# One row buffer and one shared room in SBUF for both layers, with the next layer's input weights loaded in the combine

**Trace summary.** One profiled execution on the slowest core, in us unless ns is written; L12 is line 12 of the kernel. 1 busy time (PEld: TensorE's weight loads), 2 busy tenths in 40 slices (PEclk: granted clock), 3 DMA queues, 4 the chain that ended last, 5 costly groups with the idle time before them and its releaser, 6 DMA issues. The chain is left out here.

```text
span 3450.1 us, 33831 instructions
## 1 busy us (share of the span) xinstructions
PE 3227.6 (94%) x11241; PEld 1688.1 (49%) x11241; DVE 1146.7 (33%) x2497; ACT 671.5 (19%) x1244; POOL 673.9 (20%) x895
## 2 busy tenths in 40 slices
PE   8999999899998999999999779789999999999995
PEld 4445434754446544444445335554464545444442
DVE  0013333665434522122222455841463212212114
ACT  1002444276401111111111011220010111111110
POOL 0011343111100022222222006510001222222220
PEclk9999999599998999999999889899999999999997
DMA  3010300000212289999999543120215999999993
GB/s 124 25 45 10 122 0 27 12 1 1 87 67 90 111 319 339 348 347 344 338 350 341 193 128 54 64 111 25 88 57 216 348 346 342 342 352 332 345 316 107
DMA packets 162801, 622.44 MB, mean 180 GB/s; under 512 B 44613, under 2 KB 59781, under 8 KB 112005
## 3 DMA queue, kind: packets, MB, share of 16 engines
q1 hardware_dynamic: 123860, 515.83, 39.8%
q0 software_dynamic: 38832, 105.19, 11.6%
HBM read 559.64 MB, written 97.52 MB: 190 GB/s over the span
## 5 line engine op out<-in xcount | busy, mean ns | idle before, releaser
L1896 PE MATMUL m0e_ps<-m_w,m0e_xT 128*128 128x512 f32 x1024 | 461.8, 594 | 0.2 <-DMA m_w<-in_l_w_up 0.2
L1896 PE MATMUL m1e_ps<-m_w,m1e_xT 128*128 128x512 f32 x1024 | 461.5, 594 | 0.0
L1896 PEld LDWEIGHTS m0e_ps<-m_w,m0e_xT 128*128 128x128 f32 x1024 | 186.0, 192 | 185.8 <-issue 185.4
L1896 PEld LDWEIGHTS m1e_ps<-m_w,m1e_xT 128*128 128x128 f32 x1024 | 186.0, 192 | 185.2 <-issue 185.2
L1275 POOL DMA_INDIRECT m_work<-h,m_idx x128 | 133.4, 1042 | 626.2 <-DVE m_idx L1272 594.3
L1919 PE MATMUL m1e_ps<-m_w,m1e_aT 128*128 128x512 f32 x512 | 230.2, 592 | 1.0 <-DVE m1e_aT L2000 1.0
L1919 PE MATMUL m0e_ps<-m_w,m0e_aT 128*128 128x512 f32 x512 | 230.2, 592 | 1.0 <-DVE m0e_aT L2000 1.0
L306 PE MATMUL proj_ps_mm<-proj_w,proj_xT 128*128 128x512 f32 (+1 forms) x512 | 198.8, 544 | 0.0
L1919 PEld LDWEIGHTS m1e_ps<-m_w,m1e_aT 128*128 128x128 f32 x512 | 97.2, 190 | 123.1 <-issue 123.1
L1919 PEld LDWEIGHTS m0e_ps<-m_w,m0e_aT 128*128 128x128 f32 x512 | 97.2, 190 | 123.1 <-issue 123.1
L306 PEld LDWEIGHTS proj_ps_mm<-proj_w,proj_xT 128*128 128x128 f32 x512 | 95.6, 190 | 90.3 <-issue 85.1
(11 more groups left out here) (561 smaller groups left out, 4787.1 us busy)
## 6 DMA issues: line engine op xcount, KB each, us to landing
m_w<-in_l_w_gate SPq DMA_DIRECT2D x130, 1024.0 KB, 7.6
m_w<-in_l_w_up SPq DMA_DIRECT2D x130, 1024.0 KB, 15.2
m_w<-in_l_w_down SPq DMA_DIRECT2D x130, 1024.0 KB, 17.8
proj_w<-in_l_w_in SPq DMA_DIRECT2D x5, 2048.0 KB, 7.7
sums<-sb_zeros SPq DMA_DIRECT2D x16, 512.0 KB, 12.1
m_w<-sums SPq DMA_DIRECT2D x16, 512.0 KB, 6.7
ao_xr<-in_x SPq DMA_DIRECT2D x8, 512.0 KB, 4.0
h<-m0h_low SPq DMA_DIRECT2D x8, 512.0 KB, 2.8
```

The source lines that it names most:

```text
L1896: x = pe.matmul(ps_gu[:, s % 2, :], xT[:, s % 2, c, :], M.gu(s, c), start=(c == 0), stop=(c == KC - 1))
```

**Old kernel.**

- median (3 runs): 3453.2 us (3443.49 to 3456.11)
- profiled execution: 3451.89 us, span 3450.1 us, mean granted clock 0.958
- TensorE matmul busy: 3227.6 us (94%)
- VectorE, ScalarE, GpSimd busy: 1146.7, 671.5, 673.9 us
- DMA moved: 622.44 MB, mean 180 GB/s

**Reference program.**

```python
# layer 0: attention            # layer 1: state-space mixer
proj = x @ w_in                 u = (x @ w_in).reshape(B, S, 64, 16)
# stick-breaking heads,         # complex-diagonal scan per group
# sparse heads                  y = gelu(scan(u)); y = y * sigmoid(y @ w_glu)
f = concat(o_a, o_b) @ w_out    f = y @ w_out

# behind each of them: mixture of experts
scores = sigmoid(xf @ router)                      # 64 experts, 8 groups
eidx = top6(biased scores in the best 4 groups)    # per token
dest = pad_start[se] + arange - start[se]          # rank of a token in its expert
routed = sum over the 6 of gate * (silu(h @ w_gate) * (h @ w_up)) @ w_down
f = routed + (silu(xf @ sh_gate) * (xf @ sh_up)) @ sh_down
```

**Modification.** Rows: one buffer `acc` of 8 tiles serves attention output, both mixtures and the mixer, and every tile holds tokens 8 apart, in layer 0 too. The mixer turns its rows out of `acc`, and writes its input projection and later its transposed output over them. Room: a second buffer of 4 x 3 x 2048 elements per partition is by turns the experts' weights, the mixer's input weights and matrices, scan operands and the weights of the gate and output. The mixer's input weights are loaded in the combine, ahead of the stores, and the combine no longer waits for those stores. In the attention output all transposes stand ahead of the matmuls. In routing the logits of a tile follow the transposes of the next tile, and the ranks come from two matmuls over all tiles, with sums over earlier tiles made on VectorE.

```diff
 class Handover:
-        self.low = ctx.enter_context(... [P, NT // 2, D] ...)
+        self.acc = ctx.enter_context(nc.sbuf_tensor(f"{name}_acc", [P, NT, D], F32, side="right"))
+    def make_room(self, nc, ctx):
+        self.room = ctx.enter_context(nc.sbuf_tensor(f"{self.name}_room", [P, 4, 3, 2048], F32, side="right"))
+        self.weights = Weights(self.m, "w", self.part(2 * KC * D, 3 * KC * D).rearrange("p (c n) -> p c n", c=KC))
+    def stored(self, stages):
+        return 16 * NT * stages
...
 # attention output, TensorE
-            transposes(0)
             for i in range(NT):
-                if i + 1 < NT:
-                    transposes(i + 1)
+                transposes(i)
+            for i in range(NT):
...
-                        lhs = keep["qaT"][:, c, i * P:(i + 1) * P] if c < 4 else oT[:, i % 2, c - 4, :]
+                        lhs = (keep["qaT"] if c < 4 else oT)[:, c % 4, i::NT]
...
 # routing, TensorE
+            for i in range(NT):
+                for n in (2 * i, 2 * i + 1):
+                    ...
+                        x = pe.transpose(ps_t[:, n % 2, c * P:(c + 1) * P],
+                                         M.tile(i)[:, c0 + c::KC], M.ident[:, :])
+                if i:
+                    logits(i - 1)
+            logits(NT - 1).then_inc(logits_done, 1)
...
-            for j in range(NT):
-                x = pe.matmul(ps_r[:, 0, :], before[:, 1, :], mem[:, j, :], start=(j == 0), ...)
+            x = pe.matmul(ps_r[:, 0, :], before[:, 1, :], earlier[:, NT, :], start=True, stop=True, ...)
...
-            for i in range(NT):
-                for j in range(i + 1):
-                    x = pe.matmul(ps_p[:, i, :], before[:, 0 if j == i else 1, :], mem[:, j, :], ...)
+            pe.matmul(ps_p[...], before[:, 0, :], mem[...], start=True, stop=False)
+            x = pe.matmul(ps_p[...], before[:, 1, :], earlier[:, 0:NT, :]..., start=False, stop=True)
...
 # routing, VectorE
+            for i in range(NT - 1):
+                then(dve.tensor_tensor(earlier[:, i + 1, :], earlier[:, i, :], mem[:, i, :], ALU.add))
+            dve.tensor_tensor(earlier[:, NT, :], earlier[:, NT - 1, :], mem[:, NT - 1, :], ALU.add).then_inc(members, 1)
...
 # combine, SyncE
         for i in range(NT):
             sp.dma_start(rows[:, i, :], sum_rows[i]).then_inc(rows_in[i], 16)
+        if next_w is not None:
+            M.hand.weights.load(sp, next_w)
         for i in range(NT):
             sp.wait_ge(tile_done, i + 1)
-            sp.dma_start(h_out[i], M.tile(i)).then_inc(stored, 16)
-        sp.wait_ge(stored, 16 * NT)
+            sp.dma_start(h_out[i], M.tile(i)).then_inc(M.hand.landed, 16)
...
 # mixer input
-            sp.dma_start(ident[:, :], c_ident).then_inc(c_in, 16)
-            for j in range(2):
-                sp.dma_start(ht[:, j, :], rows[j]).then_inc(h_in[j], 16)
...
-            weights.load(sp, w_in)
...
-                        x = pe.transpose(ps_t[...], ht[:, j % 2, (4 * half + c) * P:(4 * half + c + 1) * P], ident[:, :])
+                        x = pe.transpose(ps_t[...], hand.tile(j)[:, (4 * half + c) * P:(4 * half + c + 1) * P], ident[:, :])
...
-                    x = pe.transpose(ps_t[...], u[:, g, :, :].rearrange("p j h -> p (j h)"), ident[:, :])
+                    x = pe.transpose(ps_t[...], u[:, g::NG], ident[:, :])
...
+            if n == 0:
+                act.wait_ge(hand.landed, hand.stored(2))
-            act.activation(u[:, half * NQ:(half + 1) * NQ, j, :], ps_u[...], ACT.Copy).then_inc(u_done, 1)
+            act.activation(hand.tile(j).rearrange("p (h g) -> p g h", g=NG)[:, half * NQ:(half + 1) * NQ, :], ps_u[...], ACT.Copy).then_inc(u_done, 1)
```

More of the change, by code:

```diff
@@ L121, with __init__ @@
     PIECES = [(0, slice(0, 4)), (0, slice(4, 8)), (1, slice(0, 8))]
-    def __init__(self, m, name):
-        self.tile = m.sb(name, [P, KC, D])
+    def __init__(self, m, name, tile=None):
+        self.tile = m.sb(name, [P, KC, D]) if tile is None else tile
         self.here = [m.sem(f"{name}_here{k}") for k in range(len(self.PIECES))]
@@ L1171, in stage_attention_out @@
         x_in = [m.sem(f"x_in{k}") for k in range(2)]
+        x_rows, out_rows = (a.rearrange("(p i) d -> i p d", i=NT) for a in (x, h_out))
         block = ctx.enter_context(nc.Block())
@@ L1249, with __init__ @@
 class Moe:
-    def __init__(self, nc, ctx, name, sums, w_gate, w_up, w_down, hand):
+    def __init__(self, nc, ctx, name, sums, w_gate, w_up, w_down, hand, stages):
         m = self.m = Stage(nc, ctx, name)
@@ L1387, in _, with logits @@
             pe.wait_ge(M.hand.ident_in, 16)
[L1388 to L1398, removed]
-            for i in range(NT):
+            def logits(i):
+                pe.wait_ge(t_act, i + 1)
+                pe.wait_ge(t_dve, i + 1)
                 for c in range(KC):
@@ L1402, in _ @@
                                   skip_group_check=True)
-            x.then_inc(logits_done, 1)
+                return x
+            for i in range(NT):
+                for n in (2 * i, 2 * i + 1):
+                    c0 = 4 * (n % 2)
+                    if n >= 2:
+                        pe.wait_ge((t_act, t_dve)[n % 2], n // 2)
+                    for c in range(4):
+                        x = pe.transpose(ps_t[:, n % 2, c * P:(c + 1) * P],
+                                         M.tile(i)[:, c0 + c::KC], M.ident[:, :])
+                    x.then_inc(transposed, 1)
+                if i == 1:
+                    pe.wait_ge(rw_in, 16)
+                if i:
+                    logits(i - 1)
+            logits(NT - 1).then_inc(logits_done, 1)
             pe.wait_ge(sw_in, 48)
@@ L1408, in _ @@
             pe.wait_ge(members, 1)
-            for j in range(NT):
-                x = pe.matmul(ps_r[:, 0, :], before[:, 1, :], mem[:, j, :], start=(j == 0), stop=(j == NT - 1), skip_group_check=True)
+            x = pe.matmul(ps_r[:, 0, :], before[:, 1, :], earlier[:, NT, :], start=True, stop=True, skip_group_check=True)
             x.then_inc(cnt_done, 1)
-            for i in range(NT):
-                for j in range(i + 1):
-                    x = pe.matmul(ps_p[:, i, :], before[:, 0 if j == i else 1, :], mem[:, j, :], start=(j == 0), stop=(j == i),
-                                  skip_group_check=True)
+            pe.matmul(ps_p[:, :, :].rearrange("p i e -> p (i e)"), before[:, 0, :], mem[:, :, :].rearrange("p i e -> p (i e)"), start=True, stop=False)
+            x = pe.matmul(ps_p[:, :, :].rearrange("p i e -> p (i e)"), before[:, 1, :], earlier[:, 0:NT, :].rearrange("p i e -> p (i e)"), start=False, stop=True)
             x.then_inc(pos_done, 1)
@@ L1713, in combine_programs @@
     ps = banks[:, :, :].rearrange("p (i a) d -> p i (a d)", a=2)
-    (gb_in, summed, centred, var_ready, rstd_ready, tile_done, dve_step, stored) = (m.sem(n) for n in
-        "gb_in summed centred var_ready rstd_ready tile_done dve_step stored".split())
+    (gb_in, summed, centred, var_ready, rstd_ready, tile_done, dve_step) = (m.sem(n) for n in
+        "gb_in summed centred var_ready rstd_ready tile_done dve_step".split())
     rows_in = [m.sem(f"rows_in{i}") for i in range(NT)]
@@ L2027, in _, with moe_layer, stage_ssm_input @@
             combine.vector(dve)
-def moe_layer(nc, name, sums, h, weights, ln_g, ln_b, consts, hand, c_tok, rows, h_out):
+def moe_layer(nc, name, sums, h, weights, ln_g, ln_b, consts, hand, stages, h_out, next_w):
     router, bias, w_gate, w_up, w_down, sh_gate, sh_up, sh_down = weights
+    rows, sum_rows, out_rows = (a.rearrange("(p i) d -> i p d", i=NT) for a in (h, sums, h_out))
     with ExitStack() as ctx:
[L2034 to L2039, removed]
+        M = Moe(nc, ctx, name, sums, w_gate, w_up, w_down, hand, stages)
+        stage_route(nc, M, h, rows.rearrange("i p d -> p i d")[:, :, D:], router, bias, sh_gate, sh_up, sh_down, "c_tok8", consts)
+        stage_experts(nc, M, h, ln_g, ln_b, sum_rows, out_rows, next_w)
+def stage_ssm_input(nc, hand, lam_re, lam_im, log_dt, b_re, b_im, c_re, c_im, d_skip, diag16, uT, power, reverse, bbar, into, out_of, decay, unit, turn, inside_d):
     with ExitStack() as ctx:
         m = Stage(nc, ctx, "si")
-        ht = m.sb("ht", [P, 2, D])
         hT = m.sb("hT", [P, 2, KC, P])
-        weights = Weights(m, "w")
+        weights, ident = hand.weights, hand.ident
         w = weights.tile
-        u = e_y[:, :].rearrange("p (g j h) -> p g j h", g=NG, j=L)
+        u = hand.acc[:, :, :].rearrange("p j d -> p (j d)")
         lam = m.sb("lam", [NQ, 3, P])
@@ L2089, in stage_ssm_input @@
         C3 = TWO_PI - C1 - C2
-        h_in = [m.sem(f"h_in{k}") for k in range(2)]
-        rows = h.rearrange("(c j) d -> j c d", j=L)
         block = ctx.enter_context(nc.Block())
@@ L2203, in transposes @@
                     for c in range(4):
-                        x = pe.transpose(ps_t[:, half, c * P:(c + 1) * P], ht[:, j % 2, (4 * half + c) * P:(4 * half + c + 1) * P], ident[:, :])
```

(62 more changed lines are left out.)

62 lines of the change are left out of this document (28 added, 34 removed).

**Outcome.** The edit saved 1.5% of the run time.

| | before | after |
|---|---|---|
| median | 3454.65 us (4 runs, 3443.49 to 3458.98) | 3400.39 us (4 runs, 3399.17 to 3409.31) |
| profiled execution: span, mean granted clock | 3450.1 us, 0.958 | 3399.1 us, 0.963 |

The ratio after to before is 0.9853, with a 95% interval of 0.9824 to 0.9882. The kernel got 54 us faster, about twice what was forecast, and lies under the range.

What follows compares the result with a forecast made beforehand. TensorE, 94% busy, was taken to set the time nearly everywhere. Seam 9, ranks 16 and logits overlap 3 sum to 28 us off 3453, so 3425 us, 8 in 10 between 3408 and 3442.

Steps and rivals of the forecast that it cites:

- Overlapping logits with transposes gives perhaps 1.5 us a layer.: Routing, TensorE: running logits among the transposes was put at perhaps 1.5 us a layer, 3 us in all.
- may lose that penalty (another 12 us off) or bring it into layer 1 too (12 us back): Routing: layer 0's logits ran at half clock, 26.36 us against 14.48; the new order could end or double that, 12 us either way.
- The ranks, 8 us a layer: Routing, TensorE: three wide matmuls of about 2 us replace ranks taking 1.90 and 8.20 us; 8 us a layer, 16 in all.
- The eight added sums: Routing, VectorE: sums added for the ranks, about 2 us, expected to fit behind TensorE's hidden parts.
- The seam between combine and mixer, 5 + 3.8, about 9 us: Combine to mixer: 14.9 us before the first projection matmul falls to about 10, plus 3.8 us of later waits; about 9 us.
- the second wait for rows: Mixer input: TensorE's 3.8 us wait for later rows, after the 22.3 us for the first ones, counted as gained.
- The attention output, 0 us: Attention output: eight groups of transposes first cost what their later absence saves, 0 us.
- That stationary operands with strides load as fast as contiguous ones: TensorE weight loads: stationary operands with strides of 8 and 64 elements were taken to load as fast as contiguous ones.
- the feared way to end slower: Mixer projection's stride-64 transposes and scattered copies take several times as long, both routings at half clock: about 3475 us; slower 0.03.

**Why the prediction was wrong: right direction, logits and clock mis-sized.**

The kernel went from 3454.65 to 3400.39 us, 54 us faster; 28 us faster was forecast, with 3408 as the lower end of the range. The forecast named the stages where most of the time came from. It failed on the size of two terms, and both lie in the stretch of TensorE from the first transpose to the end of the logits in routing.

- **The main cause.** The new order of the logits, a tile's logits behind the next tile's transposes, brought 22.6 us by itself: put alone into the old kernel it gave 3432.3 us against 3454.9. By the two traces of the whole change about 9 us of that is overlap (4.7 us a layer) and 13.4 us clock (12.2 us up to the first matmul of the shared expert's hidden layer, 1.2 us in its first part). In them the stretch from the first transpose to that matmul got 16.9 us shorter in layer 0 and 4.7 us shorter in layer 1; layer 0's logits alone went from 26.4 us at half clock to 15.1 us at full clock.
- **"Overlapping logits with transposes gives perhaps 1.5 us a layer."** This step is the first that failed: it gave 4.7 us in layer 1, where no fall of the clock had a part. The forecast gave no working for its 1.5 us; the listed waits in the old order, 1.0 us ahead of the later transposes and 0.8 us ahead of the logits, come to about as much. But the whole row of transposes was paced by the copies out of PSUM, one tile in 1.50 us once the clock was full, while the eight transposes of a tile among the logits take 0.93 us. In layer 1 the eight tiles took 13.3 us up to the first logits matmul in the old order and 9.0 us in the new (3.4 us for the first two tiles, 0.93 us for each of six); the other 0.4 us is in the logits. Short rows in a timeline with a steady step longer than their work hide more than the listed waits.
- **The clock "may lose that penalty (another 12 us off) or bring it into layer 1 too (12 us back)".** This is the step that put the time out of the range: the loss of the penalty and its doubling were priced alike, and the sum left both out. The measured term is 13.4 us off; with the overlap at 4.7 us a layer and nothing for the clock the sum would have been 3418.6 us, inside the range. The new order, put alone into the old kernel or as part of the whole change, had no half clock among the logits of either layer once the clock had risen. The old order put back in the new kernel took 3418.9 us, spread over 33 us, with layer 1's logits at 26.6 us. In the old kernel the times suggest the fall in most runs, but only one execution was traced: of 28 runs one came in at 3437.9 us with a mean clock of 0.963, the others at 3447.8 us or more; in two other series, 11 runs, the lowest took 3443.5 and 3442.0 us. That the idle time between the transposes is what lets the clock fall is likely and not shown: with that idle time filled by small matmuls the old order took 3409.9 us, four runs within 5 us, and both rows of logits took 14.5 us, but they did so in five of eight traced rows with the idle time too.
- **Phase counts too.** In the old kernel, moving the attention output's transposes ahead of its matmuls, ahead of routing and worth 1.9 us in the timeline, took 13.5 us off; in the traced execution layer 0's logits then ran at full clock. The four traces with the old order show what differed. The transposes begin at half clock, and the clock rose 2.9 to 6.2 us behind the first of them. In the three rows of logits that fell to half clock it had risen 7.8 to 9.2 us ahead of the first logits matmul, in the five that kept full clock 9.6 to 10.3 us ahead. No run set that distance on purpose, so it is a pattern and not a shown cause. The Trainium skill, TensorE: Matmul & The Clock Gate, section "What's actually happening", says that the window in which activity is watched runs freely and does not restart with the kernel. The rise after 2.9 to 6.2 us of the same transposes agrees with that; a start by pure chance would not explain why all ten runs with the moved transposes took 3449.1 us or less, and 25 of the 28 runs of the old kernel more.
- **The ranks, 8 us a layer.** Right: from the first rank matmul to the next hidden part 9.8 us became 1.9 us in both layers, and the change made alone gave 15.2 us. The eight added sums took 1.8 + 0.2 us on VectorE (1088.26 to 1090.3) and ended before TensorE was through with the hidden parts at 1091.78.
- **The seam between combine and mixer, 5 + 3.8, about 9 us.** The sum came out, partly by luck. From VectorE's last tile to the first projection matmul 14.9 us became 8.3 us, 6.7 us off where 5 was put: with rows and weights in SBUF and no wait for the stores, the mechanism was the forecast one. Behind it 3.4 us more were gained up to the end of the projections (2146.69 became 2106.22). That is near the 3.8 us of the second wait for rows, which is indeed gone, but it is a balance: 3.85 us of waiting and some 4.7 us of half clock went (the projections' busy time from 116.1 to 112.3 us, the transposes behind the wait from 1.97 to 1.04 us), and 2.4 us of waiting for VectorE and 2.9 us of half clock behind that wait came. None of these three was forecast. Loading the weights late again cost one wait of 1.2 us, so the early load is a small part.
- **The attention output, 0 us.** It gave 1.9 us, a small miss. The transposes moved ahead ran largely while the output weights were still on their way (TensorE had waited 3.1 us for them), and they also used up the cold start: the first eight matmuls took 3.83 us in place of 5.20.
- **That stationary operands with strides load as fast as contiguous ones.** Wrong, and cheap here. Weight loads of the attention output took 313 ns in place of 190 with a stride of 8 elements, all under matmuls that start 430 ns apart. The last transposes of the mixer input, with a stride of 64, took 253 ns in place of 141 for each load and gave back 1.5 us in all; the scattered copies ahead of them, ScalarE's from PSUM, took 1065 ns in place of 597, on an engine that waits 67.9 us for those projections. So the feared way to end slower, these transposes and copies several times as long, did not come. The Trainium skill, SBUF — State Buffer, section "Door 1: The DMA port swizzle (why `[64,N]` ≈ `[32,N]`)", says that accesses that leave a line of 16 bytes each time, a stride over four float32, pay for it; both measurements agree in direction, each load and copy being slower with such a stride.

The groups of weight loads, before and after:

```profile
L1210 PEld LDWEIGHTS ao_ps_y<-ao_w,ao_oT 128*128 128x128 f32 x128 | 24.3, 190 | 30.6 <-issue 30.6
...
L2254 PEld LDWEIGHTS si_ps_t<-ss_ident,ss_e_y 128*128 128x128 f32 x64 | 6.9, 141 | 4.7 <-DVE sb__uT L2441 4.1 <-DVE sb__into L2438 0.6
```

```profile
L1216 PEld LDWEIGHTS ao_ps_y<-ao_w,keep_kaT 128*128 128x128 f32 x128 | 40.1, 313 | 14.8
...
L2257 PEld LDWEIGHTS si_ps_t<-hd_ident,hd_acc 128*128 128x128 f32 x64 | 10.1, 253 | 3.1 <-DVE hd_room L2446 2.7 <-DVE hd_room L2443 0.4
```

The second number behind the first bar is the mean of one load. The first pair lost nothing, as the room under each matmul was there (the weight loads' own idle time went from 30.6 to 14.8 us, and the mean of one matmul stayed at 592 ns); the second pair has too little room.

What stays open: whether the idle time or the moment at which the clock rises decides a fall, and how often it comes, since each kernel was traced once; and at the seam the rows kept in SBUF and the dropped wait for the stores were not tried apart.

**What to carry to other kernels.**

When the same work takes 26 us in one place and 14 us in another at different granted clocks, look at what TensorE did just ahead of the fall: here short idle times between small matmuls, paced by copies, stood ahead of every fall among the logits, though not every such row fell. Fill them with useful work of TensorE: that gave the overlap, and no fall among the logits stood in any trace with it. A penalty that stands in the profile of the kernel before belongs in the sum when the change rebuilds the very stretch ahead of it. Measure a paced row by its step against its work and not by the waits that are listed, and allow for strided stationary operands wherever the load is not under a long matmul.

**What was not expected of the hardware.**

- Once fallen, the clock did not come back while TensorE was busy without a pause: 23 us of back-to-back 64-column matmuls stayed at half clock in the old kernel, and it rose only at 1085, when the 512-column matmuls had begun (1082.75). The same row of matmuls entered at full clock kept it for 14.5 us. The Trainium skill, TensorE: Matmul & The Clock Gate, section "A second HAM failure mode: psum-queue depth-cycling", tells of short idle times between groups of matmuls that let the clock fall and rise again; the falls agree in what stands ahead of them, waits of up to 0.35 us in every 1.50 us and 0.83 us just ahead of the logits, but here the clock fell once and stayed down for 27 us.
- A small change ahead of a stage can be worth more than its own time: 1.9 us less ahead of routing came with 13.5 us less in all, and in the traced execution the fall in the next stage did not come.
- A wait of 2.9 us in the mixer's input stage let the clock fall inside it: the 32 matmuls behind it took 6.58 us at half clock where they had taken 3.68 us behind a wait of 0.53 us. It did not always: with the old order of the logits in the new kernel the wait was 2.9 us too, and all 128 of these matmuls took 14.7 us, as in the kernel before, against 17.6 us.
